# A transformer step on eight cores: the end copies on ScalarE, the slab stores earlier, the slots of the weight ring refilled out of turn

## The chip, the cores and the metric

The kernel runs on the 8 cores of one Trainium2 chip, one program on each core. The metric is device time in microseconds of the slowest core.

## What is computed

One inference step of a decoder layer with post-norm, for a prompt of 256 tokens and for 8 sequences of 4 new tokens each, in fp32. D_MODEL is 2048, D_FF 5632, HEAD_DIM 64.

```python
h = in_proj(x, w_in)               # q/k/v of mixer A, q/k/v of three groups of mixer B, two gates
oa = window attention of mixer A   # 16 query heads, 2 kv heads, window 128, sinks
ob = dilated attention, 3 groups   # windows (128,1) (512,4) (2048,16), 8 heads each, joined by denominators
mix = (sigmoid(ga) * (oa @ w_oa) + sigmoid(gb) * (ob @ w_ob)) @ w_out
h = layer_norm(ALPHA * x + mix)
gate, up = split(h @ w_ffn_in)
y = layer_norm(ALPHA * h + (silu(gate) * up) @ w_ffn_out)
...
# for the 8 sequences the caches are appended to:
kv_all = concatenate([cache, new k and v rows]);  returned: kv_all[:, DEC_SEQ:]
```

The last line matters here: besides `y` the kernel returns each cache shifted by four rows. Per sequence (one on each core) these are 124 rows of caches a and b1, 508 rows of b2 and 2044 rows of b3, with 1024 floats in each row of a b cache (a key half and a value half of 512) and 256 in a row of cache a. So most of a cache is copied from DRAM to DRAM.

## The kernel before

Each core handles 32 prompt tokens (every eighth) and one of the sequences, 36 rows, and reads all the weights. The weights come as a stream of 125 **chunks**, 2 MB each in most cases, through a ring of six SBUF slots `raw0` to `raw5` (`RING`, `CHUNKS`), and TensorE multiplies each as it lands.

- Chunks 0 to 41 (`STREAM`) are the input projection: 4 chunks for each group of columns. Chunks 28 to 31 are the last key/value group (`G_KVQA`, 1.5 MB each), 32 to 41 two of the gates. Among these lie two chunks that hold no weights: 34 (`C_KEYS`) and 40 (`C_VALUES`) are **slabs**, the rows of caches b2 and b3 that attention reads, keys in the one, values in the other (2.03 MB each, in runs of 2 KB). They are used by TensorE and are also stored from the slot to the new caches. The rows next to them in the caches are what the copies move.
- Chunks 42 to 47 are the merge matrices, 48 to 55 `w_out`, 56 to 99 `w_ffn_in`, 100 to 119 `w_ffn_out`, 120 to 124 its tail in smaller parts.

**SP** issues all these loads in order (L363 to L397). Chunk c goes to slot c % 6 and waits until chunk c - 6 is used up: TensorE counts `chunk_used` up after each chunk's last matmul. Where chunk c - 6 was a slab (c is 40 or 46), SP waits in addition for `kept_out`, the semaphore of the slab stores (L370, L371). Chunk 40 is the values slab itself, since 34 and 40 share slot 4. A wait of SP holds back all loads behind it. At the end SP stores `y` in two halves (L400) and waits for them.

**GpSimd** (`pool`) issues the small loads, and the output stores and copies, in a fixed order: `shift(first, last)` issues the **pieces** of the cache copy, from DRAM to DRAM, each after a certain chunk is used (`SHIFT_AT`). There are 18 pieces: `ca` (0.127 MB), `c1` (0.508 MB) and 16 of `c3` (0.393 MB, as 16 runs of 24 KB). Ten are issued in the middle, and eight at the end, once chunk 122 has landed (L488 to L490). Between them GpSimd copies the query tiles `QBD` and `QAS` (L465, L470) that the sample logits read, issues the six `kvb` stores and `kva` (L475, L476), the keys stores and the values stores (`store_kept`, L442, four DMAs each) and the load of `LNR`. Last it waits for all pieces and all slab stores.

**ScalarE** evicts PSUM banks, computes the exponentials and sigmoids; its last step is `root(1)`, which loads the table of Sqrt, and waits for VectorE's variance. **TensorE** waits for each chunk (`chunk(c)`), and does the attention's small matmuls between halves of chunks by the table `between`: with the keys slab (chunk 34) the turned keys, half of chunk 35, then the sample logits, which read `QAS`.

Of the kernel before, what the change touches and what calls it, by code (L numbers as in the profile page):

```python
# [24 lines left out]
P = 128  # L25
# [3 lines left out]
DB, DS = 8, 4  # L29
# [19 lines left out]
RING = 6  # L49
# [13 lines left out]
G_V1Q1, G_Q2K1, G_V3K3, G_V2K2, G_Q3QA, G_KVQA, G_GATE = range(7)  # L63
# [29 lines left out]
CHUNKS = C_TAIL + len(F2_TAIL)  # L93


S_NEW = P
S_B2 = S_NEW + BG * DS
# [7 lines left out]
NG = P - 1  # L105
# [6 lines left out]
PIECES = [("ca", 16, 1984, 0, 1984), ("c1", 16, 7936, 0, 7936)] + C3_RUNS  # L112
SHIFT_AT = (16, 18, 20, 22, 25, 28, 42, 44, 46, 48)

# [62 lines left out]
def build(nc, a, o):  # L177
# [3 lines left out]
    with ExitStack() as ctx:  # L181
# [94 lines left out]
        def sem(name):  # L276
            return ctx.enter_context(nc.semaphore(name))
# [8 lines left out]
        tz_out, kv_out, copy_out, y_out = sem("tz_out"), sem("kv_out"), sem("copy_out"), sem("y_out")  # L286
        kept_out = sem("kept_out")

# [19 lines left out]
        def landed(c):  # L308

            return 16 * sum(KEPT_IN.get(n, 1) for n in range(c % RING, c + 1, RING))  # L310

# [6 lines left out]
        def kept(c):  # L318

            return raw[c % RING][:, :].rearrange("p (g t e) -> p g t e", g=2, t=DS)  # L320

# [23 lines left out]
        def _(sp):  # L345
# [8 lines left out]
            def load_kept(c, kv):  # L354

                for g, name in enumerate(("c2", "c3")):
                    for first, last in SPREAD:
                        p = slice(first, last)
                        sp.dma_start(kept(c)[p, g], kept_rows(a[name], g, kv, p)).then_inc(raw_in[c % RING], 16)
                    if kv:  # L360
                        sp.dma_start(kept(c)[NG:P, g], a["cv23"][g, 0:1]).then_inc(raw_in[c % RING], 16)

            xa = a["xa"].rearrange("(m k) (q s) t e -> m (k q) (s t) e", k=2, s=2)  # L363
            for c in range(CHUNKS):
# [3 lines left out]
                if c >= RING:  # L368
                    sp.wait_ge(chunk_used, c - RING + 1)
                if c - RING in (C_KEYS, C_VALUES):  # L370
                    sp.wait_ge(kept_out, 64 if c - RING == C_KEYS else 128)  # L371
                if c in (C_KEYS, C_VALUES):
                    load_kept(c, int(c == C_VALUES))
                    continue
                dst = raw[c % RING][:, :]
                pair = dst.rearrange("p (k e) -> p k e", k=2)
# [16 lines left out]
                else:  # L393
                    half, m, first, sets = F2_TAIL[c - C_TAIL]
                    src = a["w_f2_tail"][half].rearrange("(m k) (q s) e -> m (k q) s e", k=2, s=2)[m][:, first:first + sets, :]
                    dst = dst[:, 0:D // 2 * sets].rearrange("p (s e) -> p s e", s=sets)
                sp.dma_start(dst, src).then_inc(raw_in[c % RING], 16)  # L397
            for b in range(2):
                sp.wait_ge(y_done, b + 1)
                sp.dma_start(o["y"][b], Y[0:M + T, b, :]).then_inc(y_out, 16)  # L400
            sp.wait_ge(y_out, 32)


        @block.gpsimd
        def _(pool):
# [17 lines left out]

            def shift_piece(name, runs, step, first, n):

                src, dst = (bass.AP(t.tensor, t.offset + first, [[step, runs], [1, n]]) for t in (a[name], o["new_" + name]))
                pool.dma_start(dst, src).then_inc(copy_out, 16)  # L427

            def shift(first, last):

                for n, c in enumerate(SHIFT_AT):
                    if first <= c < last:
                        pool.wait_ge(chunk_used, c)
                        shift_piece(*PIECES[n])

            def store_kept(c, kv):

                pool.wait_ge(raw_in[c % RING], landed(c))
                for g, name in enumerate(("c2", "c3")):
                    for first, last in SPREAD:  # L440
                        p = slice(first, last)
                        pool.dma_start(kept_rows(o["new_" + name], g, kv, p), kept(c)[p, g]).then_inc(kept_out, 16)  # L442

# [15 lines left out]
            for g, job, when in ((1, 3, G_V3K3), (0, 4, G_V2K2), (2, 6, G_Q3QA)):  # L459
                shift(shifted, USED[when])  # L460
                shifted = USED[when]
                pool.wait_ge(turn_copied, job)
                for par in range(2):
                    q = slice(64 * par, 64 * par + 64)
                    nc.gpsimd.tensor_copy(QBD[q, g, :, DS * par:DS * par + DS], QBT[g][q, :, OWN:T]).then_inc(qbd_done, 1)  # L465
            pool.wait_ge(turn_copied, 7)
            for t in range(2):
# [3 lines left out]

            shift(shifted, USED[G_KVQA])
            pool.wait_ge(own_copied, COPIED[G_KVQA])
# [3 lines left out]

            store_kept(C_KEYS, 0)
            shift(USED[G_KVQA], USED_CV)
# [4 lines left out]
            shift(USED_CV, C_F1)  # L484

            pool.wait_ge(raw_in[(CHUNKS - 3) % RING], landed(CHUNKS - 3))
            for piece in PIECES[len(SHIFT_AT):]:
                shift_piece(*piece)  # L488
            pool.wait_ge(copy_out, 16 * len(PIECES))
            pool.wait_ge(kept_out, 128)  # L490


        @block.scalar
        def _(act):
# [72 lines left out]
            for i in range(FP):  # L567
                gate_and_up(i)
                sigmoid(i)
                if i == 0:  # L570
                    gain_copies(4, 8)
            root(1)

# [225 lines left out]
        def _(pe):  # L799
# [9 lines left out]
            def chunk(c):  # L809
                pe.wait_ge(raw_in[c % RING], landed(c))  # L810
                return raw[c % RING]

# [476 lines left out]
```

## Time and profile before

| | us |
|---|---|
| median of three runs | 851.62 |
| lowest, highest | 849.53, 860.03 |
| the profiled execution, slowest core | 848.97 |
| its span, core 5 (spans of the 8 cores: 835.8 to 847.1) | 847.1 |
| TensorE matmul busy in the span | 669.5 (79%) |
| DVE, ACT, POOL busy | 58.9, 39.9, 40.1 |

The span is the time from the first to the last instruction of the slowest core; the profiled execution's own time is 1.9 us more. The trace is of that one execution, and all its times are counted from the start of the span. The whole kernel moves 270.68 MB by DMA on each core, of which 12.09 MB are written to HBM. Of DMA a profile shows the issue (an instruction on SP, GpSimd or ScalarE) and the semaphore at landing; "DMA share" is the mean busy share of the core's 16 DMA engines and can come out a little over 1. GB/s counts a copied byte once.

### The profile page before, as it was taken

How to read it: one execution, taken by the hardware profiler on the slowest of the kernel's cores; microseconds unless marked ns; L12 is line 12 of the kernel's file. 1: busy time of each engine (PE TensorE's matmuls, PEld its weight loads, DVE VectorE, ACT ScalarE, POOL GpSimd, SP SyncE). 2: the span in 40 equal slices, each digit the busy share in tenths (PEclk: the TensorE clock that was granted, in tenths of full speed). 3: DMA queues.
4: the chain of work that ended last, by engine and by line, in shares of the span. 5: the costliest groups of instructions: out<-in, count | busy, mean ns of one | idle time of the engine just before them, and what ended most of it. 6: DMA issues, size and time to landing. Idle time of an engine off the chain costs nothing.

```text
span 847.1 us, 6186 instructions; the slowest of 8 cores (835.8 to 847.1 us)
## 1 busy us (share of the span) xinstructions
PE 669.5 (79%) x2772; PEld 244.0 (29%) x2772; DVE 58.9 (7%) x167; ACT 39.9 (5%) x78; POOL 40.1 (5%) x87
## 2 busy tenths in 40 slices
PE   3999999697899999988879777757668677577680
PEld 0233333232344557333222222212222223222220
DVE  0010001010014210010020000000000000000001
ACT  0002000000002100000101000000000000000000
POOL 2006000000003010000000000000000000000010
PEclk9999999999899986999989998999998999988995
DMA  8999999999999799999999999999999999999986
GB/s 264 334 320 301 325 333 335 285 320 312 339 244 324 272 273 334 296 310 326 342 347 343 346 333 342 345 347 341 344 343 342 347 337 344 341 347 342 340 275 149
DMA packets 30566, 270.68 MB, mean 320 GB/s; under 512 B 7593, under 2 KB 9796, under 8 KB 14008
## 3 DMA queue, kind: packets, MB, share of 16 engines
q1 hardware_dynamic: 22972, 256.29, 91.3%
q0 software_dynamic: 3440, 13.98, 5.7%
q10 hardware_dynamic: 4128, 0.02, 0.3%
q8 instruction: 22, 0.36, 0.2%
q14 instruction: 4, 0.03, 0.0%
HBM read 265.11 MB, written 12.09 MB: 327 GB/s over the span
## 4 chain that ended last, share of the span: by engine, by line
DMA 55%; PE 41%; DVE 2%; issue 0%; SPq 0%
PE bank L801 40%; DMA raw<-in_w_f 38%; DMA raw<-in_w_pairs 10%; DMA raw<-in_w_out 8%; PE bank L804 1%; DVE U L778 0%; DVE X L785 0%; DVE STATS L767 0%; DVE KT L694 0%; DVE Y L785 0%; DVE SA L678 0%; SPq L367 0%; DVE MV L769 0%; DVE VAR L774 0%; DVE KT L693 0%
## 5 line engine op out<-in xcount | busy, mean ns | idle before, releaser
L801 PE MATMUL bank<-raw,X1T 128*64 128x512 f32 x704 | 182.2, 666 | 68.5 <-DMA raw<-in_w_f 68.4
L801 PE MATMUL bank<-raw,XA 128*64 128x512 f32 (+3 forms) x480 | 167.8, 578 | 22.5 <-DMA raw<-in_w_pairs 22.5
L801 PE MATMUL bank<-raw,XQ 128*64 128x512 f32 x416 | 135.7, 665 | 8.5 <-DMA raw<-in_w_pairs 8.5
L801 PE MATMUL bank<-raw,HT 128*64 128x512 f32 x352 | 91.4, 666 | 38.4 <-DMA raw<-in_w_f 38.4
L801 PEld LDWEIGHTS bank<-raw,X1T 128*64 128x64 f32 x704 | 51.7, 151 | 190.8 <-DMA raw<-in_w_f 96.6
L801 PEld LDWEIGHTS bank<-raw,XA 128*64 128x64 f32 (+1 forms) x480 | 56.6, 160 | 123.7 <-issue 97.4
L801 PEld LDWEIGHTS bank<-raw,HT 128*64 128x64 f32 x352 | 31.0, 151 | 97.7 <-issue 96.7
L801 PEld LDWEIGHTS bank<-raw,XQ 128*64 128x64 f32 x416 | 33.4, 149 | 71.7 <-issue 59.9
L801 PE MATMUL bank<-raw,MIXT 128*64 128x512 f32 x128 | 33.0, 656 | 11.7 <-DMA raw<-in_w_out 10.5
L427 POOL DMA_DIRECT2D out_new_c<-in_c x17 | 8.3, 491 | 534.7 <-DMA raw<-in_w_f_tail 449.1
L801 PE MATMUL bank<-raw,OAT 128*64 128x512 f32 x64 | 28.3, 595 | 0.0
L794 DVE TENSOR_TENSOR HP<-bank,SG 128x256 f32<-128x256 f32 x11 | 4.7, 424 | 261.2 <-ACT SG L564 261.2
L801 PEld LDWEIGHTS bank<-raw,MIXT 128*64 128x64 f32 x128 | 10.4, 149 | 33.1 <-issue 31.1
L801 PE MATMUL bank<-raw,OBT 128*64 128x512 f32 x32 | 14.6, 598 | 0.0
L558 ACT ACTIVATE Z<-bank 128x512 f32<-128x512 f32 x11 | 6.6, 597 | 169.0 <-PE bank L801 169.0
L767 DVE BATCH_NORM_STATS2 STATS<-bank 128x6 f32<-128x512 f32 x4 | 2.7, 694 | 169.1 <-PE bank L801 169.1
L801 PEld LDWEIGHTS bank<-raw,OAT 128*64 128x64 f32 x64 | 8.5, 137 | 16.5 <-issue 16.3
L801 PEld LDWEIGHTS bank<-PTS,raw 128*128 128x128 f32 x64 | 11.0, 273 | 1.3 <-issue 1.3
L801 PE MATMUL bank<-PTS,raw 128*128 128x8 f32 x64 | 11.1, 317 | 0.0
L801 PE MATMUL bank<-LNR,HALF 2*128 2x512 f32 x16 | 9.0, 640 | 0.0
L804 PEld LDWEIGHTS bank<-ident,Z 128*128 128x128 f32 x44 | 6.1, 207 | 9.2 <-issue 9.2
L539 ACT ACTIVATE LNG<-bank 128x512 f32<-128x512 f32 x8 | 4.8, 597 | 77.3 <-PE bank L801 77.3
(198 smaller groups left out, 236.3 us busy)
## 6 DMA issues: line engine op xcount, KB each, us to landing
raw<-in_w_f SPq DMA_DIRECT2D x64, 2048.0 KB, 32.9
raw<-in_w_pairs SPq DMA_DIRECT2D x20, 2048.0 KB, 31.0
raw<-in_w_gates SPq DMA_DIRECT2D x16, 2048.0 KB, 28.2
raw<-in_w_out SPq DMA_DIRECT2D x8, 2048.0 KB, 32.6
raw<-in_w_merge SPq DMA_DIRECT2D x6, 2048.0 KB, 25.0
out_new_c<-in_c POOLq DMA_DIRECT2D x16, 384.0 KB, 9.1
raw<-in_w_kvqa SPq DMA_DIRECT2D x4, 1536.0 KB, 30.9
raw<-in_c SPq DMA_DIRECT2D x4, 896.0 KB
```

The costliest lines, as they stand in the source:

```text
L427: pool.dma_start(dst, src).then_inc(copy_out, 16)
L539: nc.scalar.activation(LNG[:, n // 2, n % 2, :], bank[6 + n % 2][:, :], ACT.Copy).then_inc(gain_copied, 1)
L558: nc.scalar.activation(Z[:, i % 2, :], bank[i % 2][:, :], ACT.Copy).then_inc(z_copied, 1)
L767: ins = nc.vector.bn_stats(STATS[:, b, :], bank[4 + b][:, :])
L794: link(nc.vector.tensor_tensor(HP[:, i % 2], gu[:, :, 0:M], SG[:, i % 2], ALU.mult))
L801: return nc.tensor.matmul(out, lhsT, rhs, start=start, stop=stop, **kw)
L804: return nc.tensor.transpose(out, in_, ident[q, q])
```

## The change

Four edits are made together.

1. `SLOT` replaces c % 6. The list `FREED` says in which order slots are given back: chunk c (from 6 on) takes the slot of chunk `FREED[c - 6]`, and each slab stands two places later in that list. So chunks 40 and 41 take the slots of 35 and 36, and 42 that of the keys slab; 46 and 47 take those of 41 and 42, and 48 that of the values slab.
2. GpSimd issues the keys stores before the `QAS` copies and the `kvb` stores. Keys and values have semaphores of their own.
3. `SHIFT_AT` has 14 places instead of 10, so 4 pieces remain for the end.
4. Those four are issued by ScalarE between its last sigmoid and `root(1)`, on the same condition (chunk 122 landed). GpSimd no longer waits for anything at its end; SP waits for all pieces beside `y`.

```diff
+FREED = list(range(CHUNKS - RING))
+for c in (C_VALUES, C_KEYS):
+    FREED.insert(c + 2, FREED.pop(c))
+SLOT = list(range(RING))
+for c in FREED:
+    SLOT.append(SLOT[c])
...
-SHIFT_AT = (16, 18, 20, 22, 25, 28, 42, 44, 46, 48)
+SHIFT_AT = (16, 18, 20, 22, 24, 26, 28, 30, 35, 37, 42, 44, 46, 48)
...
-        kept_out = sem("kept_out")
+        kept_out = [sem("keys_kept_out"), sem("values_kept_out")]
+        late_copy_out = sem("late_copy_out")
...
-            return 16 * sum(KEPT_IN.get(n, 1) for n in range(c % RING, c + 1, RING))
+            return 16 * sum(KEPT_IN.get(n, 1) for n in range(c + 1) if SLOT[n] == SLOT[c])
+
+        def run_pair(name, runs, step, first, n):
+
+            return [bass.AP(t.tensor, t.offset + first, [[step, runs], [1, n]]) for t in (o["new_" + name], a[name])]
...
                 if c >= RING:
-                    sp.wait_ge(chunk_used, c - RING + 1)
-                if c - RING in (C_KEYS, C_VALUES):
-                    sp.wait_ge(kept_out, 64 if c - RING == C_KEYS else 128)
+                    last = FREED[c - RING]
+                    sp.wait_ge(chunk_used, last + 1)
+                    if last in (C_KEYS, C_VALUES):
+                        sp.wait_ge(kept_out[int(last == C_VALUES)], 64)
...
-                sp.dma_start(dst, src).then_inc(raw_in[c % RING], 16)
+                sp.dma_start(dst, src).then_inc(raw_in[SLOT[c]], 16)
             for b in range(2):
                 sp.wait_ge(y_done, b + 1)
                 sp.dma_start(o["y"][b], Y[0:M + T, b, :]).then_inc(y_out, 16)
+            sp.wait_ge(copy_out, 16 * len(SHIFT_AT))
+            sp.wait_ge(late_copy_out, 16 * (len(PIECES) - len(SHIFT_AT)))
             sp.wait_ge(y_out, 32)
...
+            shift(shifted, USED[G_KVQA])
+            store_kept(C_KEYS, 0)
             pool.wait_ge(turn_copied, 7)
             for t in range(2):
                 for kv in range(KVH):
                     q = slice(64 * kv, 64 * kv + 64)
                     nc.gpsimd.tensor_copy(by4(QAS[q, kv, 16 * t:16 * t + 16]), QAT[t][q, :, OWN:T]).then_inc(qbd_done, 1)
 
-            shift(shifted, USED[G_KVQA])
             pool.wait_ge(own_copied, COPIED[G_KVQA])
...
-            store_kept(C_KEYS, 0)
             shift(USED[G_KVQA], USED_CV)
             store_kept(C_VALUES, 1)
             pool.wait_ge(chunk_used, USED_CV)
             pool.wait_ge(kv_out, 16 * 7)
             pool.dma_start(LNR[:, :, :, :], a["lnr"]).then_inc(late_in, 16)
             shift(USED_CV, C_F1)
-
-            pool.wait_ge(raw_in[(CHUNKS - 3) % RING], landed(CHUNKS - 3))
-            for piece in PIECES[len(SHIFT_AT):]:
-                shift_piece(*piece)
-            pool.wait_ge(copy_out, 16 * len(PIECES))
-            pool.wait_ge(kept_out, 128)
...
                 sigmoid(i)
                 if i == 0:
                     gain_copies(4, 8)
+            act.wait_ge(raw_in[SLOT[CHUNKS - 3]], landed(CHUNKS - 3))
+            for piece in PIECES[len(SHIFT_AT):]:
+                act.dma_start(*run_pair(*piece)).then_inc(late_copy_out, 16)
             root(1)
```

On SP's queue, where the values slab (chunk 40, `in_c` and `in_cv`) and the loads behind it stand; `raw_49` to `raw_54` are the six slots. Before:

```order
L397 DMA raw_52<-in_w_gates 128x4096 [waits chunk_used]
L359 DMA raw_53<-in_c 112x4x512 [waits kept_out,chunk_used]
...
L397 DMA raw_54<-in_w_gates 128x4096 [waits chunk_used]
L397 DMA raw_49<-in_w_merge 128x2x2048 [waits chunk_used]
L397 DMA raw_50<-in_w_merge 128x2x2048 [waits chunk_used]
L397 DMA raw_51<-in_w_merge 128x2x2048 [waits chunk_used]
L397 DMA raw_52<-in_w_merge 128x2x2048 [waits chunk_used]
L397 DMA raw_53<-in_w_merge 128x2x2048 [waits kept_out,chunk_used]
```

And with the change:

```order
L412 DMA raw_52<-in_w_gates 128x4096 [waits chunk_used]
L373 DMA raw_54<-in_c 112x4x512 [waits chunk_used]
...
L412 DMA raw_49<-in_w_gates 128x4096 [waits chunk_used]
L412 DMA raw_53<-in_w_merge 128x2x2048 [waits keys_kept_out,chunk_used]
L412 DMA raw_50<-in_w_merge 128x2x2048 [waits chunk_used]
L412 DMA raw_51<-in_w_merge 128x2x2048 [waits chunk_used]
L412 DMA raw_52<-in_w_merge 128x2x2048 [waits chunk_used]
L412 DMA raw_49<-in_w_merge 128x2x2048 [waits chunk_used]
L412 DMA raw_53<-in_w_merge 128x2x2048 [waits chunk_used]
L412 DMA raw_54<-in_w_out 128x4096 [waits values_kept_out,chunk_used]
```

The wait for the keys stores has moved two loads down, from chunk 40 to 42, and that for the values stores from 46 to 48; the order of the loads is the same.

On GpSimd's queue, from the last `QBD` copies on. Before:

```order
L465 COPY QBD<-TT 64x4x4
L470 COPY QAS<-TT 64x16 [waits turn_copied]
L470 COPY QAS<-TT 64x16 x3
L427 DMA out_new_c<-in_c 16x6144 [waits chunk_used]
L475 DMA out_kvb<-NAT 36x512 [waits own_copied]
L475 DMA out_kvb<-NAT 36x512 x5
L476 DMA out_kva<-NAT 36x256
L442 DMA out_new_c<-raw_53 448x1x512 [waits raw_in4]
```

And with the change:

```order
L477 COPY QBD<-TT 64x4x4
L446 DMA out_new_c<-in_c 16x6144 [waits chunk_used] x2
L454 DMA out_new_c<-raw_53 448x1x512 [waits raw_in4]
L454 DMA out_new_c<-raw_53 60x1x512
L454 DMA out_new_c<-raw_53 112x4x512
L454 DMA out_new_c<-raw_53 15x4x512
L484 COPY QAS<-TT 64x16 [waits turn_copied]
L484 COPY QAS<-TT 64x16 x3
L488 DMA out_kvb<-NAT 36x512 [waits own_copied]
```

The keys stores and the pieces of chunks 28 and 30 now stand ahead of the `QAS` copies, and the seven output stores behind them.

## Rows read from the trace of the kernel before

**Rows 1.** The page: the slowest core, and GB/s in 40 slices of 21.2 us.

```profile
span 847.1 us, 6186 instructions; the slowest of 8 cores (835.8 to 847.1 us)
...
GB/s 264 334 320 301 325 333 335 285 320 312 339 244 324 272 273 334 296 310 326 342 347 343 346 333 342 345 347 341 344 343 342 347 337 344 341 347 342 340 275 149
```

**Rows 2.** The page: the chain that ended last, by engine.

```profile
DMA 55%; PE 41%; DVE 2%; issue 0%; SPq 0%
```

**Rows 3.** Stretches: PE, PEld, DVE, ACT, POOL busy (count), PEclk, DMA share, GB/s.

```profile
195.00:210.00 15.00, 9.73 (x42) 3.05 (x40) 0.69 (x1) 0.00 (x0) 0.49 (x1) 0.89 0.99 299
...
280.00:310.00 30.00, 30.00 (x210) 15.39 (x208) 5.41 (x17) 4.12 (x11) 0.00 (x0) 0.83 0.77 228
350.00:424.00 74.00, 62.28 (x260) 23.95 (x257) 3.52 (x8) 3.88 (x6) 1.16 (x3) 0.95 1.00 322
445.00:821.80 376.80, 269.85 (x1076) 86.75 (x1074) 9.33 (x22) 15.96 (x29) 0.00 (x0) 0.91 1.00 341
```

**Rows 4.** The same view, stretches of one microsecond.

```profile
290.00:291.00 1.00, 1.00 (x9) 0.55 (x9) 0.91 (x2) 0.98 (x5) 0.00 (x0) 1.00 0.59 242
...
297.00:298.00 1.00, 1.00 (x12) 0.84 (x11) 0.00 (x0) 0.00 (x0) 0.00 (x0) 1.00 0.00 0
```

**Rows 5.** Waits of SP: us in total, times, longest.

```profile
SPq L371 <- DMA out_new_c<-raw: 39.1, 2, 28.3
...
SPq L181 <- DMA out_y<-Y: 10.8, 1, 10.8
...
SPq L181 <- PEq L181: 4.7, 1, 4.7
```

**Rows 6.** SP's timeline: start and length (us), line, issues merged.

```profile
238.17 30.06 SPq L397 DMA_DIRECT2D raw<-in_w_gates  x5
296.62 1.89 SPq L359 DMA_DIRECT2D raw<-in_c  x2
...
334.70 0.37 SPq L397 DMA_DIRECT2D raw<-in_w_merge  x1
```

**Rows 7.** GpSimd's timeline: slab stores (four each) and the end pieces.

```profile
268.30 2.61 POOL L442 DMA_DIRECT2D out_new_c<-raw  x4
311.01 2.51 POOL L442 DMA_DIRECT2D out_new_c<-raw  x4 [40.10 <-DMA raw<-in_cv]
...
821.83 3.83 POOL L427 DMA_DIRECT2D out_new_c<-in_c  x8 [449.09 <-DMA raw<-in_w_f_tail]
```

**Rows 8.** The closing instructions (durations in ns), and `y`'s issue in the timeline.

```profile
L181 POOLq DRAIN  x1: 5705/5705/5705, 841.1 to 841.1; - x1
L181 SPq COMPARE_BRANCH  x1: 33/33/33, 842.2 to 842.2; - x1
...
829.60 1.75 SPq L400 DMA_DIRECT2D out_y<-Y  x2
```

**Rows 9.** The pieces from 800 us on: issue (ns), and time to landing.

```profile
L427 POOL DMA_DIRECT2D out_new_c<-in_c x8: 486/486/488, 821.8 to 825.2; - x8
...
DMA to landing us min/median/max: 6.6/13.2/15.8
```

**Rows 10.** Stretches around the start of the end pieces, columns as in rows 3.

```profile
822.00:824.00 2.00, 2.00 (x12) 0.75 (x10) 0.70 (x1) 0.00 (x0) 2.00 (x5) 1.00 0.17 49
824.00:826.00 2.00, 1.62 (x8) 0.23 (x4) 0.34 (x1) 0.00 (x0) 1.65 (x4) 0.90 1.07 184
```

**Rows 11.** ScalarE's timeline: its two DMAs, the last table load, and SD.

```profile
38.92 28.63 ACTq L512 DMA_DIRECT2D KN<-in_ck  x2
...
700.70 1.28 ACT L544 ACT_TABLE_LOAD   x1
...
827.96 0.29 ACT L546 ACTIVATE SD<-VAR,EPSC 128x1 f32<-128x1 f32 x1 [125.76 <-DVE VAR L774]
```

**Rows 12.** TensorE's timeline: chunks 35 and 36 (halves), and chunk 41.

```profile
285.81 3.65 PE L801 MATMUL bank<-raw,XQ 128*64 128x512 f32 x16
...
290.42 1.94 PE L801 MATMUL bank<-raw,XQ 128*64 128x512 f32 x8
...
334.33 6.47 PE L801 MATMUL bank<-raw,XQ 128*64 128x512 f32 x16
```

More of the change, by code:

```diff
@@ L318, in kept @@
         def kept(c):
-            return raw[c % RING][:, :].rearrange("p (g t e) -> p g t e", g=2, t=DS)
+            return raw[SLOT[c]][:, :].rearrange("p (g t e) -> p g t e", g=2, t=DS)
         def halves(job):
@@ L358, in load_kept @@
                         p = slice(first, last)
-                        sp.dma_start(kept(c)[p, g], kept_rows(a[name], g, kv, p)).then_inc(raw_in[c % RING], 16)
+                        sp.dma_start(kept(c)[p, g], kept_rows(a[name], g, kv, p)).then_inc(raw_in[SLOT[c]], 16)
                     if kv:
-                        sp.dma_start(kept(c)[NG:P, g], a["cv23"][g, 0:1]).then_inc(raw_in[c % RING], 16)
+                        sp.dma_start(kept(c)[NG:P, g], a["cv23"][g, 0:1]).then_inc(raw_in[SLOT[c]], 16)
             xa = a["xa"].rearrange("(m k) (q s) t e -> m (k q) (s t) e", k=2, s=2)
@@ L374, in _ @@
                     continue
-                dst = raw[c % RING][:, :]
+                dst = raw[SLOT[c]][:, :]
                 pair = dst.rearrange("p (k e) -> p k e", k=2)
@@ L422, in bias @@
                 pool.dma_start(dst, bass.AP(tz_dram.tensor, head * TZ_ALL + first, rows)).then_inc(bias_in, 16)
-            def shift_piece(name, runs, step, first, n):
-                src, dst = (bass.AP(t.tensor, t.offset + first, [[step, runs], [1, n]]) for t in (a[name], o["new_" + name]))
-                pool.dma_start(dst, src).then_inc(copy_out, 16)
             def shift(first, last):
@@ L433, in shift @@
                         pool.wait_ge(chunk_used, c)
-                        shift_piece(*PIECES[n])
+                        pool.dma_start(*run_pair(*PIECES[n])).then_inc(copy_out, 16)
             def store_kept(c, kv):
-                pool.wait_ge(raw_in[c % RING], landed(c))
+                pool.wait_ge(raw_in[SLOT[c]], landed(c))
                 for g, name in enumerate(("c2", "c3")):
@@ L441, in store_kept @@
                         p = slice(first, last)
-                        pool.dma_start(kept_rows(o["new_" + name], g, kv, p), kept(c)[p, g]).then_inc(kept_out, 16)
+                        pool.dma_start(kept_rows(o["new_" + name], g, kv, p), kept(c)[p, g]).then_inc(kept_out[kv], 16)
             for j in range(4):
@@ L809, in chunk @@
             def chunk(c):
-                pe.wait_ge(raw_in[c % RING], landed(c))
-                return raw[c % RING]
+                pe.wait_ge(raw_in[SLOT[c]], landed(c))
+                return raw[SLOT[c]]
             def bias_table():
```

## Prediction, made before the changed kernel ran

> **What bounds the kernel now.** I read the page first. The GB/s row by slices lies near 340 from the middle of the span on, with one low pair of slices (272, 273) and a low tail (275, 149) [rows 1]. The chain of waits agrees: 55% DMA, 41% TensorE [rows 2]. So this is a weight stream. What counts is how long its 16 engines stand idle, and what else is put through them.
>
> The table by stretch sizes it [rows 3]: 341 GB/s with weights alone (445 to 821.8 us), 322 and 299 GB/s in two stretches where copy pieces run beside weights, and 0.77 of the engines' time between 280 and 310 us. The finer stretches show the hole: share 0.59 at 290 us and 0.00 at 297 [rows 4]. SP's waits name its cause: SP waited 39.1 us for `out_new_c<-raw`, the slab stores, 28.3 us of it in one wait [rows 5]. SP's timeline shows this wait end at 296.62 us, where the values slab goes out; the last weight issue ahead of it belongs to the group that ends at 268.2 [rows 6]. GpSimd issued the keys stores at 268.30 [rows 7]: they landed 28.3 us later, and by then the five loads issued ahead had all landed. TensorE felt nothing at once (it is busy all 30 us of that stretch [rows 3]), since it was working through slots already landed, but of the 377 us from 445 on it is busy for 270 only [rows 3], and the chain there is DMA, so each microsecond lost at 290 comes back there.
>
> The tail is the second place. GpSimd issues eight copy pieces from 821.83 on [rows 7]; `y` is issued at 829.60 and 831 and SP gets it only at 842.2, a wait of 10.8 us [rows 5, 8]. Landing times of 6.6 to 15.8 us after the issue put the last piece at 825.2 + 15.8 = 841.0 us [rows 9]. Then SP waits 4.7 us more: GpSimd's DRAIN runs from 841.1 for 5.705 us [rows 5, 8].
>
> **The change, part by part.**
>
> *Tail: eight pieces become four, GpSimd leaves the end.* Copy data moves from 824 us on (DMA share 0.17 before, 1.07 after) [rows 10], so eight pieces take 841.0 - 824.0 = 17.0 us, 2.1 us each. I give ScalarE's four the same start, 2.2 us after their release at 821.8, and the same price: 821.8 + 2.2 + 8.4 = 832.4 us. TensorE's and VectorE's last steps are untouched, so `y`'s second half is issued at 831.3. How long an unhindered `y` takes no row shows. Below it is bounded by 1.2 us, its lag behind the last copy (842.2 - 841.0), and above by 6.6, the quickest landing of a piece [rows 9]; nearer to the lag, since it is half a piece and has no DMA descriptors made by GpSimd, I take 3.0: 834.3, and 0.3 for SP's last steps: 834.6. GpSimd issues its last middle piece 449.09 us before 821.83 [rows 7] and now waits for nothing after, so its DRAIN lies far under the stream; were it to lie at the end all the same, 4.7 us would come back. Tail: 847.1 - 834.6 = 12.5 us gained, 8.9 (with 6.6) to 13.3 (copies done, `y` 1.2 behind).
>
> *ScalarE's own time.* It wakes at 821.8, issues four DMAs, then loads the Sqrt table (1.28 us) and must be at SD at 827.96 [rows 11]. That leaves 4.8 us for four issues. GpSimd's take 0.49 us each [rows 7]; ScalarE's only two DMAs took 28.63 us together [rows 11], but each has 2048 runs of one element (16 x 128), where a piece has 16 runs. I take 0.5 and charge nothing; at 1.5 each the end would move 1.3 us. Nothing else is queued behind them.
>
> *Four more pieces in the middle.* The list goes from ten to fourteen places; 25 becomes 24 and 26, and 30, 35, 37 are new, all ahead of chunk 41. The stream is saturated there, so a piece is not hidden: it costs its bytes and what it slows. In 350 to 424 us, with three pieces, (341 - 322) x 74 = 1.41 MB are missing, 4.1 us, 1.4 us a piece, and its own 0.393 MB at 341 GB/s is 1.15: 2.5 us. The dearest stretch is 195 to 210 us, with one piece: 42 x 15 = 0.63 MB, 1.85 + 1.15 = 3.0 [rows 3]. The cheapest thinkable is 1.15. I take 2.5: four cost 10.0 us (4.6 to 12.0). The Trainium skill prices this lower: DMA: Bandwidth & Descriptors (Anatomy of one DMA, SWDGE path) fits a DMA as 2.0 us plus bytes over 436 GB/s, of which only the second part adds up in a queue, an estimated 0.9 us a piece and 3.6 us for four. The stretches above do not agree, but none of them isolates a piece.
>
> *The hole at 290 us.* Two edits bear on it. Stores first: the keys stores no longer wait behind QAS and seven output stores. They cannot start before the slab has landed, and three pieces now ahead of it (the added one of 24 and 26; 28, which GpSimd held back behind QAS, now at its place; 30) cost it 7.5 us, so they start about where they did. With nothing of GpSimd's queued ahead of them they should take nearer to the values stores' 23.7 us (311.01 to 334.7) than 28.3 [rows 6, 7]: landed near 291. Out of turn: chunks 40 and 41 now take the slots of 35 and 36, each released one chunk later than in turn but with no store to wait for. The end of chunk 35 is at 287.6 (the first half of 285.81's group), of chunk 36 at 292.3 [rows 12]; before, SP was free for them at 296.62 and after [rows 6]. Chunk 42, which wants the keys slot, follows at 292 to 294. Meanwhile the queue that ran dry at 290 holds 7.5 us more of pieces, so it lasts to 297. The values slab arrives in it at 288: the hole closes whole. Its size is (1 - 0.77) x 30 = 6.9 us. What is late next: chunks 46 and 47 wait for one chunk more than before (SP can issue 46 when chunk 41 is done, at 334.33 + 6.47 = 340.8 [rows 12], not at 334.7 [rows 6]), over a queue that then holds some 10 us; no hole. QAS comes after the keys stores' 2.61 us, about 270; the sample logits that read it are in TensorE's order behind the turned keys, which need the same slab, and half of chunk 35: nothing. The `kvb` stores and LNR go later and nothing near waits for them.
>
> Sum: +10.0 - 6.9 = +3.1 us for the moment at which the last weights land (-2.3 to +5.1), -12.5 for what follows. In all **-9.4 us** (-15.6 to -3.8). On the profiled execution, 848.97 us with a span of 847.1, that is 839.6. The median of the runs is 851.62, 2.65 above it; I add half of that: **841 us**.
>
> **Rivals.**
>
> *Pieces nearly free.* If the middle has slack that share 1.0 conceals (the engines are counted busy while they wait for memory), four pieces cost 1.15 us each: 4.6 - 6.9 - 12.5 = -14.8, 835.5 us. For it: in 350 to 424 us TensorE was busy for 62.28 of 74 [rows 3], so part of the bytes missing there may be TensorE's pace and not the pieces'. Against: the share was 1.00 all that time. By the page's 0.9 us named above it would be 834.5.
>
> *The queue runs dry again, or the hole only moves.* If the keys stores land late because they now compete with more pieces, SP stands at chunk 42 in place of 40; or slots given back one chunk later leave nothing queued near 341 us. The pieces' 10.0 us then stand against no gain in the middle: -2.5, 847.8 us; with pieces at 3.0 and `y` at 6.6, +12.0 - 8.9 = +3.1, 853.4 us, slower than before. It decides from a keys store of over 31 us (267 + 31 = 298), against 28.3 and 23.7 seen.
>
> *Too few engines on ScalarE's queue.* A piece at the end moves 0.393 MB in 2.1 us over 16 engines, 11.7 GB/s each. If ScalarE's queue spread a DRAM to DRAM piece over n engines only, four would take 134/n us; below n = 7 the end is later than now, and at n = 1 by some 115 us. A piece is 16 runs, and SP's weights of 128 rows reach 341 GB/s, which speaks against it. The Trainium skill (DMA: Bandwidth & Descriptors, why a DMA increments its semaphore by 16) lets the slowest dimension set the number, 16 for such a piece; no run here shows it.
>
> *GpSimd's DRAIN stays at the end* for another reason than its waits: -4.7, 845.6 us.
>
> **Chances.** Forecast 0.64, nearly free 0.12, dry again 0.17, few engines 0.03, DRAIN stays 0.04. Two per cent, about what a measurement of this kernel can tell from no change, is 834.6 or 868.7 us. Below 834.6 lie half of the nearly free case and the forecast's edge: 0.10. Above 868.7 lies few engines: 0.03. Within: 0.87. The range is 833 to 850: the forecast's bounds with 1 to 2 us of run to run, the nearly free case nearly whole, and the better part of dry again; it leaves out under 0.2.
>
> **What would show it.** In the changed profile: SP's wait for keys kept under 3 us and none over 10; share near 1 in 280 to 310; the last weights' release at 823 to 826 against 821.8; `y` landing within 4 us of its issue; no GpSimd DRAIN after 800; the tail from the release of the copies to the end 13 us, not 25. A release at 820 or earlier means that pieces were nearly free; one at 830 that the hole stayed. What would make the forecast wrong above all is the price of a piece beside weights, taken from averages over long stretches, and `y`'s own time.

## The result, and the profile after

The changed kernel takes 842.32 us (median of 7 runs, 839.8 the lowest) against 851.6 for the kernel before. Set against each other the ratio is 0.9891, with a 95% interval of 0.987 to 0.9913: 9.3 us faster, 7.4 to 11.1. That is 1.1%, clear of no change, and 841 had been forecast. In this text all effects are given by such ratios, which leave out executions in which one die ran slow, times 851 us.

The page of the profiled execution (slowest core, GB/s in slices, chain by engine):

```profile
span 844.5 us, 6185 instructions; the slowest of 8 cores (834.3 to 844.5 us)
...
GB/s 251 331 320 307 314 338 330 303 298 328 300 276 300 321 275 338 270 295 316 335 344 342 346 343 348 344 327 331 346 341 343 348 343 345 342 331 345 343 344 177
...
DMA 57%; PE 40%; DVE 2%; issue 0%; SPq 0%
```

Of the two low slices of [rows 1] (272, 273) one is gone (321). The other, from 296 to 317 us, is as low as before (275), and a new one (270) stands two slices later. This execution took 846.34 us, 4.0 more than the median, so it is no good measure of how far the last weights moved; a second profile of the same kernel (below) serves for that.

SP's waits, where [rows 5] had 39.1, 10.8 and 4.7 us:

```profile
SPq L386 <- DMA out_new_c<-raw: 4.3, 1, 4.3
SPq L418 <- DMA out_y<-Y: 2.6, 1, 2.6
...
SPq L190 <- PEq L190: 0.2, 1, 0.2
```

All three long waits went. But the keys stores did not become quicker. On GpSimd's and SP's timelines:

```profile
267.62 2.67 POOL L454 DMA_DIRECT2D out_new_c<-raw  x4 [26.94 <-DMA raw<-in_c]
...
307.06 41.57 SPq L412 DMA_DIRECT2D raw<-in_w_merge  x5
```

They were issued from 267.62 us on, and SP's wait for them ended at 307.06: 39.4 us, where the kernel before took 28.3 [rows 5]. Only the last 4.3 us of it held SP, since chunks 40 and 41 no longer stand behind this wait.

The stretches that answer to [rows 3] (columns as there), with one at 332 us that the experiments turn on:

```profile
280.00:310.00 30.00, 30.00 (x190) 16.00 (x191) 5.41 (x17) 4.12 (x11) 0.50 (x1) 0.72 1.00 294
332.00:344.00 12.00, 12.00 (x53) 10.69 (x55) 0.54 (x3) 0.00 (x0) 0.54 (x1) 0.50 0.99 336
350.00:424.00 74.00, 63.08 (x264) 24.20 (x262) 4.18 (x8) 3.88 (x6) 1.46 (x3) 0.95 0.99 311
```

The share between 280 and 310 us rose from 0.77 to 1.00: by this measure the hole of [rows 4] is closed. The bytes rose from 228 to 294 GB/s and not to the 341 of weights alone; a full share does not mean full speed. The end, as [rows 8, 9] show it for the kernel before: GpSimd's and SP's DRAIN, ScalarE's four issues with the time to landing, and in the timeline the issues and SD:

```profile
L190 POOLq DRAIN  x1: 11242/11242/11242, 382.0 to 382.0; - x1
...
L190 SPq DRAIN  x1: 13/13/13, 844.3 to 844.3; - x1
```

```profile
L580 ACTq DMA_DIRECT2D out_new_c<-in_c x4: 587/596/612, 831.5 to 833.4; - x4
...
DMA to landing us min/median/max: 5.1/7.3/8.3
```

```profile
831.50 2.48 ACTq L580 DMA_DIRECT2D out_new_c<-in_c  x4
837.44 0.29 ACT L552 ACTIVATE SD<-VAR,EPSC 128x1 f32<-128x1 f32 x1 [1.93 <-DVE VAR L783]
839.08 2.41 SPq L415 DMA_DIRECT2D out_y<-Y  x2
```

The last piece lands at 833.4 + 8.3 = 841.7 us at the latest, `y` 2.6 us after SP began to wait, at 844.1, and the span ends at 844.5: 13.0 us from the release of the copies to the end, where it was 847.1 - 821.8 = 25.3. GpSimd's DRAIN is even longer than before, 11.2 us, but at 382 us nobody waits for it.

So the tail gave 12.3 us on the slowest cores of the two profiles (10.5 in the mean of the eight cores, below). The whole gave 9.3. By the difference the last weights must come some 3 us later in a common execution (1 us by the mean), and the sum of the forecast (+3.1 and -12.5) seems right in each part. The experiments show that the first part was right for the wrong reasons.

### The profile page after: what moved, and what is told of

Its sections match the earlier page's. It is cut to its first block, busy times and chain, and to the rows that moved or that the text cites. A ratio compares the mean times of both kernels' runs of the same rounds, so it can differ in the third digit from the quotient of the medians.

```text
span 844.5 us, 6185 instructions; the slowest of 8 cores (834.3 to 844.5 us)
## 1 busy us (share of the span) xinstructions
PE 677.7 (80%) x2772; PEld 249.0 (29%) x2772; DVE 58.5 (7%) x167; ACT 39.9 (5%) x78; POOL 38.2 (5%) x83
## 4 chain that ended last, share of the span: by engine, by line
DMA 57%; PE 40%; DVE 2%; issue 0%; SPq 0%
PE bank L810 39%; DMA raw<-in_w_f 37%; DMA raw<-in_w_pairs 10%; DMA raw<-in_w_out 8%; DMA raw<-in_w_f_tail 2%; PE bank L813 1%; DVE U L787 0%; DVE X L794 0%; DVE STATS L776 0%; DVE KT L703 0%; DVE Y L794 0%; DVE SA L687 0%; SPq L381 0%; DVE VAR L783 0%; DVE MV L778 0%
## 5 line engine op out<-in xcount | busy, mean ns | idle before, releaser
L810 PE MATMUL bank<-raw,X1T 128*64 128x512 f32 x704 | 185.4, 676 | 68.8 <-DMA raw<-in_w_f 68.8
L810 PE MATMUL bank<-raw,HT 128*64 128x512 f32 x352 | 90.8, 664 | 34.6 <-DMA raw<-in_w_f 34.2
L810 PE MATMUL bank<-raw,MIXT 128*64 128x512 f32 x128 | 33.6, 665 | 11.4 <-DMA raw<-in_w_out 11.1
L810 PEld LDWEIGHTS bank<-PTS,raw 128*128 128x128 f32 x64 | 13.7, 332 | 1.6 <-issue 1.6
L810 PE MATMUL bank<-PTS,raw 128*128 128x8 f32 x64 | 13.8, 361 | 0.0
L446 POOL DMA_DIRECT2D out_new_c<-in_c x13 | 6.4, 495 | 117.4 <-PE bank L810 117.4
```

Of the source, the lines that this page charges most:

```text
L446: pool.dma_start(*run_pair(*PIECES[n])).then_inc(copy_out, 16)
L810: return nc.tensor.matmul(out, lhsT, rhs, start=start, stop=stop, **kw)
```

## The experiments

Twelve kernels ran, five rounds each, in three groups, each group against its own runs of the kernel before. The profile of e11 is not used. "Release" is the landing of chunk 122, after which the end copies go out, and "tail" the time from there to the end; both are means over the 8 cores of the one profiled execution, and an execution's release moves by some us from one to the next. For the kernel before they are 818.8 and 23.1 us. In e1, which leaves everything ahead of the release as it was, the release is 2.3 us earlier: a difference of that size between two profiles says nothing.

| kernel | pieces middle + end | slots given back out of turn | ratio to before (95%) | us | release | tail |
|---|---|---|---|---|---|---|
| the change | 14 + 4 ScalarE | both slabs | 0.9891 (0.987 to 0.9913) | -9.3 | 826.9 | 12.6 |
| the change again | 14 + 4 ScalarE | both | 0.99 (0.9868 to 0.9932) | -8.5 | 821.0 | 12.5 |
| e1 tail only | 10 + 8 ScalarE | none | 0.995 (0.9925 to 0.9976) | -4.3 | 816.5 | 20.0 |
| e2 middle only | 10 + 8 GpSimd | both | 0.9988 (0.9967 to 1.0008) | -1.0 | 815.6 | 23.2 |
| e3 pieces only | 14 + 4 GpSimd | none | 0.9949 (0.9928 to 0.9971) | -4.3 | 825.4 | 14.4 |
| e4 four left out | 10 + 4 ScalarE | both | 0.9825 (0.9788 to 0.9861) | -14.9 | 817.8 | 12.5 |
| e9 keys out of turn | 10 + 8 GpSimd | keys only | 0.9939 (0.9918 to 0.9961) | -5.2 | 815.4 | 24.0 |
| e5 in turn | 14 + 4 ScalarE | none | 0.989 (0.9864 to 0.9915) | -9.4 | 822.0 | 12.8 |
| e6 stores late | 14 + 4 ScalarE | both | 0.9903 (0.9872 to 0.9934) | -8.3 | 824.1 | 12.8 |
| e10 | 14 + 4 ScalarE | keys only | 0.9883 (0.9864 to 0.9902) | -10.0 | 822.8 | 12.7 |
| e7 | 12 + 6 ScalarE | both | 0.9866 (0.9842 to 0.989) | -11.4 | 818.5 | 15.3 |
| e11 | 12 + 6 ScalarE | keys only | 0.9856 (0.982 to 0.9891) | -12.3 | | |
| e12 | 10 + 8 ScalarE | keys only | 0.9904 (0.9876 to 0.9932) | -8.2 | 816.0 | 20.6 |

**e1, the tail alone.** The changed kernel with slots in turn, ten places and the stores where they were:

```diff
-for c in (C_VALUES, C_KEYS):
-    FREED.insert(c + 2, FREED.pop(c))
...
-SHIFT_AT = (16, 18, 20, 22, 24, 26, 28, 30, 35, 37, 42, 44, 46, 48)
+SHIFT_AT = (16, 18, 20, 22, 25, 28, 42, 44, 46, 48)
...
-            shift(shifted, USED[G_KVQA])
-            store_kept(C_KEYS, 0)
             pool.wait_ge(turn_copied, 7)
...
+            shift(shifted, USED[G_KVQA])
             pool.wait_ge(own_copied, COPIED[G_KVQA])
...
+            store_kept(C_KEYS, 0)
             shift(USED[G_KVQA], USED_CV)
```

> Only the end is changed: all eight end pieces go out from ScalarE and SP alone waits; slots in turn, stores late, ten pieces in the middle. My working (the tail is copy time plus GpSimd's DRAIN): the release stays where it was, the copies still take some 17 us, y lands behind them, and the DRAIN's 4.7 us go: -4.7 us. Rival (the late y came from GpSimd's queue of descriptors, not from the amount of copying): y lands within 4 us of its issue also with eight pieces, -8 to -10 us. Second rival (a piece is quicker from ScalarE's queue, 1.2 us instead of 2.1): copies done 9 to 10 us after the release, -9 us or more.

It gave -4.3 us. Its waits of SP:

```profile
SPq L416 <- DMA out_y<-Y: 10.5, 1, 10.5
...
SPq L188 <- PEq L188: 0.2, 1, 0.2
```

and its copies:

```profile
L578 ACTq DMA_DIRECT2D out_new_c<-in_c x8: 603/612/1126, 818.8 to 824.1; - x8
...
DMA to landing us min/median/max: 4.6/11.2/15.0
```

`y` is as late as before (10.5 us, [rows 5] had 10.8) though no descriptor comes from GpSimd, and eight pieces are done at 824.1 + 15.0 = 839.1, 20.3 us after the first issue (19.2 before). Both rivals fall. What ScalarE's issue and SP's waits bring by themselves is the DRAIN: 4.7 us became 0.2. `y` is late because copies are in front of it.

**e2, the two slab edits alone.** As e1, but with `FREED` and the early keys stores of the change, and the end of the kernel before (GpSimd issues the eight pieces and waits).

```diff
-            act.wait_ge(raw_in[SLOT[CHUNKS - 3]], landed(CHUNKS - 3))
-            for piece in PIECES[len(SHIFT_AT):]:
-                act.dma_start(*run_pair(*piece)).then_inc(late_copy_out, 16)
...
+            pool.wait_ge(raw_in[SLOT[CHUNKS - 3]], landed(CHUNKS - 3))
+            for piece in PIECES[len(SHIFT_AT):]:
+                pool.dma_start(*run_pair(*piece)).then_inc(copy_out, 16)
+            pool.wait_ge(copy_out, 16 * len(PIECES))
+            for kv in range(2):
+                pool.wait_ge(kept_out[kv], 64)
```

> Only the two edits on the slabs: slots refilled out of turn and the keys stores ahead of QAS and the kvb stores; ten pieces in the middle and eight at the end from GpSimd, as before. My working: the hole at 290 us closes, share near 1 in 280 to 310, the last weights and the end come 6.9 us earlier. Rival (the hole is worth less than its size, since while one core stands idle the core beside it on the same memory reads faster, as the 400 GB/s stretches show): -1 to -4 us. Rival (the hole only moves): 0.

It gave -1.0 us, with an interval that holds zero. The hole at 290 us closed, and the same view shows where it went (columns as in [rows 3]):

```profile
280.00:310.00 30.00, 30.00 (x196) 15.63 (x187) 6.25 (x19) 4.12 (x11) 2.54 (x4) 0.89 1.00 311
332.00:344.00 12.00, 12.00 (x42) 4.50 (x42) 0.54 (x3) 0.60 (x1) 1.06 (x2) 0.75 0.66 208
336.00:340.00 4.00, 4.00 (x16) 1.18 (x14) 0.00 (x0) 0.60 (x1) 0.52 (x1) 0.75 0.24 92
```

Chunk 45, the last issued before it, landed 4.1 us earlier than before (341.1 against 345.2, mean over the cores), then the DMA engines stood at a share of 0.24 for four microseconds, since chunk 46 must now wait for chunk 41. The mean share of all cores in 332 to 344 is 0.73, where it was 1.00. At chunk 57 only 2.2 us were left (426.2 against 428.4).

The other rival, that the core beside an idle one reads faster, has its marks in the same trace. In 340 to 344 us one core of each pair (0 and 1, 2 and 3, and so on) moves little and the other more than the 341 GB/s of [rows 3]. Cores 0 and 1:

```profile
340.00:344.00 4.00, 4.00 (x21) 1.38 (x18) 0.00 (x0) 0.60 (x1) 0.52 (x1) 1.00 0.35 90
340.00:344.00 4.00, 4.00 (x18) 1.47 (x18) 0.69 (x1) 0.00 (x0) 0.00 (x0) 1.00 0.99 414
```

The other pairs have 401 beside 221 GB/s, 414 beside 270 and 399 beside 162. So a hole on one core is probably worth less than its length on the clock. No run isolates this.

**e3, the pieces alone.** The list of fourteen places with the slots in turn, the stores late and the end on GpSimd; against the kernel before:

```diff
-SHIFT_AT = (16, 18, 20, 22, 25, 28, 42, 44, 46, 48)
+SHIFT_AT = (16, 18, 20, 22, 24, 26, 28, 30, 35, 37, 42, 44, 46, 48)
```

> Only the list of places is changed: fourteen pieces in the middle, four at the end from GpSimd, which still waits there; slots in turn, stores late. My working: +10.0 us in the middle and -8.4 at the end, +1.6 us. If pieces are nearly free in the middle (1.15 us each): -3.8. If a piece costs 2.5 us at both ends of the move: 0. The hole may be fuller here, since more is queued when SP stands still: then up to 7 us less in the middle.

It gave -4.3 us where I had expected +1.6. The tail shrank as expected, from 23.1 to 14.4: 8.7 us for four pieces, 2.2 each. So the middle cost 8.7 - 4.3 = 4.4 us and not 10.0. GpSimd's DRAIN is still at the end here, and SP's wait for it is

```profile
SPq L188 <- PEq L188: 2.9, 1, 2.9
```

where [rows 5] had 4.7 (1.0 to 3.7 on the eight cores, against 2.9 to 4.7): with four pieces it starts sooner, while `y` is still under way.

**e4, four pieces left out.**

```diff
-SHIFT_AT = (16, 18, 20, 22, 24, 26, 28, 30, 35, 37, 42, 44, 46, 48)
+SHIFT_AT = (16, 18, 20, 22, 25, 28, 42, 44, 46, 48)
...
-            for piece in PIECES[len(SHIFT_AT):]:
+            for piece in PIECES[len(SHIFT_AT) + 4:]:
```

> The changed kernel without four of its pieces: ten in the middle at the old places, four at the end from ScalarE, and four pieces of the cache are not copied at all, so a part of the new cache is missing. Against the changed kernel it shows the price of four pieces in the middle. My working: 10.0 us less than the changed kernel, -19.4 against before. If pieces are nearly free there: 4.6 less, -14. If 3.0 each: 12 less, -21.

It gave -14.9 us, so four pieces in the middle cost 14.9 - 9.3 = 5.6 us (6.4 against the second run of the change): 1.4 to 1.6 us each, near the "nearly free" case. By the intervals of the two runs the sum is uncertain by some 4 us either way. Its trace shows what they had been laid over:

```profile
332.00:344.00 12.00, 12.00 (x45) 5.59 (x46) 0.54 (x3) 0.60 (x1) 1.06 (x2) 0.66 0.33 96
336.00:340.00 4.00, 4.00 (x12) 1.09 (x10) 0.00 (x0) 0.00 (x0) 0.00 (x0) 0.50 0.04 10
```

Without them the DMA engines are idle for two thirds of 12 us on this core (mean share of all cores 0.58). With them the same stretch has 0.99 in the changed kernel, above. So the pieces are probably paid in part with this idle time.

**e9, only the keys slab out of turn.** This is e2 with one word less:

```diff
-for c in (C_VALUES, C_KEYS):
+for c in (C_KEYS,):
     FREED.insert(c + 2, FREED.pop(c))
```

> The two slab edits alone again (ten pieces in the middle, eight at the end from GpSimd), but only the keys slab gives its slot back out of turn: chunks 46 and 47 wait as they did before, 46 for chunk 40 and the values stores. With both slabs out of turn the hole at 290 us closed (share 1.00) and a new one opened near 336 to 344 us (0.24 and 0.78 on core 3), where chunk 46 waited for chunk 41. Theory (the second hole took back what the first had given): share at 332 to 344 back near 1 and -5 to -7 us against before, so 4 to 6 us below the run with both slabs. Rival (an idle stretch is worth little, since TensorE paces the stream up to 349 us and the slots bound how far the loads run ahead): -1 to -2 us, as with both, and another hole somewhere before 360 us.

-5.2 us against -1.0, and the intervals (0.9918 to 0.9961, 0.9967 to 1.0008) do not meet. In its trace both places are full (core 1, the slowest):

```profile
280.00:310.00 30.00, 30.00 (x191) 15.07 (x185) 6.25 (x19) 4.12 (x11) 2.03 (x4) 0.85 1.01 299
332.00:344.00 12.00, 12.00 (x42) 3.69 (x39) 0.00 (x0) 0.60 (x1) 0.52 (x1) 0.79 1.01 319
```

What the second hole cost, however, no trace shows. Chunk 57 lands at 426.0 us here and at 426.2 in e2, chunk 122 at 815.4 and 815.6; in e4, whose middle is that of e2, chunk 57 lands at 428.9. The 4.2 us between e2 and e9 stand in the times alone, and that the second hole made them is likely, not shown.

**e5, e6 and the change again.** The changed kernel with slots in turn (the diff below); with the keys stores late (the last three hunks of e1's diff); and unchanged.

```diff
-for c in (C_VALUES, C_KEYS):
-    FREED.insert(c + 2, FREED.pop(c))
```

> The changed kernel with the slots refilled in turn (chunk 40 waits for the keys stores again); everything else as in the change. It prices the out-of-turn edit alone. If closing the hole at 290 us is worth its size: 5 to 7 us slower than the changed kernel, about -3 against before. Rival (the hole is worth little since the middle is paced by TensorE and the slots): 0 to 2 us slower, -8 to -9 against before.

> The changed kernel with the keys stores back behind QAS, the pieces and the kvb stores; slots out of turn. It prices the place of the stores alone. Expected: SP's wait at chunk 42 grows from 4.3 us by the 3 to 5 us that the seven stores take, with the queue full above it: 0 to 1 us slower than the changed kernel, -8 to -9 against before. Rival (the stores' place carries the gain): 3 us or more slower.

> The changed kernel itself, beside the three others on the same chip, so that they are compared with it and not only with the kernel before. Expected -9 to -10 us against before; if the profiled execution shown first (846.34 us) was a late one of its kind, its last weights now land nearer to 823 us than to 831.

The four ratios are 0.989, 0.9903, 0.99 and 0.9891: no difference that five rounds can tell. In the full change the order of the slots, which closes the visible hole, is worth nothing: in turn it is 0.1 to 0.9 us faster by the middle values, with intervals of 2 to 3 us each way. e5 keeps a wait for the keys stores of 26.7 us and has still a share of only 0.86 at 280 to 310:

```profile
280.00:310.00 30.00, 30.00 (x196) 15.82 (x194) 6.77 (x23) 4.12 (x11) 1.02 (x2) 0.75 0.86 269
332.00:344.00 12.00, 12.00 (x52) 9.60 (x53) 0.54 (x3) 0.00 (x0) 0.54 (x1) 0.52 1.00 337
```

and takes no longer. The second profile of the change has on the same core:

```profile
280.00:310.00 30.00, 30.00 (x189) 15.81 (x190) 5.42 (x17) 4.12 (x11) 0.51 (x1) 0.72 1.00 288
332.00:344.00 12.00, 12.00 (x51) 10.17 (x53) 0.54 (x3) 0.00 (x0) 0.54 (x1) 0.50 0.98 308
```

With the hole closed it moves (288 - 269) x 30 = 0.57 MB more in the first stretch, 1.7 us at 341 GB/s where the shares differ by 4.2 us, and (337 - 308) x 12 = 0.35 MB less in the second. So e5 makes up more than half of what it loses in its hole within 40 us. With the slots in turn the pieces are also cheaper: e5 lies 5.1 us below e1, of which the tail gives 20.0 - 12.8 = 7.2, so that four pieces cost 2.1 us there (4.4 by e3), against 5.6 to 6.4 out of turn.

In e6 SP's wait at chunk 42 is 12.0 us where the second profile of the change has 3.6, and nothing comes of it, the queue being full. The keys stores take 37.6 us in e6 and 36.7 in that profile, on the slowest cores: their place in GpSimd's order does not make them quicker. That second profile has spans of 830.6 to 835.6 us, and its copies start at 823.2 us on the slowest core, a mean release of 821.0: 2.2 us later than before. It is the better picture of the change than the first.

**e10, e11, e12 and e7, where the pieces should go.** All have the end of the change; the edits are the one of e9 (not in e7) and these:

```diff
-SHIFT_AT = (16, 18, 20, 22, 24, 26, 28, 30, 35, 37, 42, 44, 46, 48)
+SHIFT_AT = (16, 18, 20, 22, 25, 28, 30, 37, 42, 44, 46, 48)
```

for e11 and e7, and the old ten places for e12.

> The changed kernel, but only the keys slab gives its slot back out of turn (46 and 47 wait as in the kernel before). With ten pieces in the middle this order gave -5.1 us where both slabs gave -1.0. If the parts add: -9 to -10 for the change and 4 us more, -13. Theory (the middle has one stock of idle DMA time, some 5 to 7 us, which either an earlier stream or more pieces can use, not both): with four more pieces most of it is used already, so -9 to -11. A result at -13 would mean that the pieces and the order draw on different idle time.

> As the run before it, with twelve pieces in the middle and six at the end from ScalarE. Two pieces fewer in the middle give back 2 x 1.4 us (the price that leaving out four showed) to 2 x 2.5; at the end y of the four-piece kernels landed 2.5 us after its issue, with the last copy landed before that, so two more pieces have 0 to 2 us of room and then cost 1.6 each (8 pieces: tail 20.0 us; 4 pieces: 12.6). Expected 0 to 2 us below the fourteen and four of the same slot order: -10 to -12. Rival (at the end each piece costs its 1.8 us in full): equal to it or up to 1 us slower.

> As the two before it, with ten pieces in the middle and eight at the end from ScalarE. Sum of the parts measured alone: -5.1 for the slot order and the stores' place, -4.2 for ScalarE's end copies: -9.3. If the stock of idle time is one and four pieces in the middle used it as well as the earlier stream does, the three divisions (14 and 4, 12 and 6, 10 and 8) lie within 2 us of each other.

> The changed kernel with both slabs out of turn as it is, but twelve pieces in the middle and six at the end from ScalarE. In this slot order the second hole (332 to 344 us) takes what the pieces leave, so two pieces fewer in the middle give back little, 0 to 3 us, and the end costs 0 to 3: within 1.5 us of the changed kernel, -8 to -10. It says whether the division of the pieces matters by itself.

e10 gave -10.0 and not -13: the 4.2 us by which "keys only" beat "both" with ten pieces in the middle are 0.7 to 1.5 us with fourteen. That fits one stock of idle time, on which pieces and an earlier stream both draw. e7 and e11, twelve and six, gave -11.4 and -12.3: the fastest two, 2 to 3 us below the change; their intervals (0.9842 to 0.989, 0.982 to 0.9891) and that of the change (0.987 to 0.9913) overlap, so that this order of the divisions is likely, not settled. The reason is in the tails of ScalarE's kernels: 12.5 us with four end pieces, 15.3 with six, 20.0 and 20.6 with eight. By these few profiles the fifth and sixth cost 1.4 us each, the seventh and eighth 2.4 to 2.7. In e7 the last piece lands at

```profile
L580 ACTq DMA_DIRECT2D out_new_c<-in_c x6: 604/612/1397, 822.9 to 826.9; - x6
...
DMA to landing us min/median/max: 6.5/9.0/9.3
```

826.9 + 9.3 = 836.2 at the latest, and SP waits for `y` for 5.1 us instead of 2.6.

## Why the prediction was right, and where it was not

**The tail was right, in its sum and in nearly all of its parts.** 12.5 us were forecast and 12.3 measured on the slowest cores of the two profiles (25.3 to 13.0); 10.5 in the mean of the cores (23.1 to 12.6), since the slowest core before had the longest tail. A piece at the end: forecast 2.1 us, measured 2.2 (e3). `y` alone: taken as 3.0, measured 2.4 to 2.6. ScalarE's issue: taken as 0.5, measured 0.60, with 1.93 us to spare before SD. The DRAIN: forecast to leave the path, and it did; with eight pieces at the end that is worth 4.3 us (e1). With four it is worth less than the 4.7 us that the forecast set on a DRAIN that stays, since in e3 it holds SP for 2.9. The rival of few engines is refuted: four pieces have landed 10.2 us after their first issue. The rule of the Trainium skill that gives such a piece 16 engines (DMA: Bandwidth & Descriptors, why a DMA increments its semaphore by 16) agrees with that. The DRAIN that stays is refuted too.

**"Four cost 10.0 us" was too much: they cost 5.6 by e4** (6.4 against the second run), 4.4 by e3 and 2.1 by e5 against e1. The step that failed is the price from two stretches, 2.5 us from (341 - 322) x 74 and 3.0 from 195 to 210 us. It took every byte missing there for the pieces' doing, but such a rate varies from one execution to the next by more than was priced: with three or four pieces 350 to 424 us moved 322 GB/s before, 311 and 322 in the two profiles of the change and 318 in e4, and 195 to 210 us moved 314 GB/s with two pieces in the change where it had moved 299 with one [rows 3]. By e4 the price of a piece, 1.4 to 1.6 us, lies between the two ends that the forecast named (1.15 and 3.0); by the others, 1.1 and 0.5, under both. The 0.9 us that came from the Trainium skill (DMA: Bandwidth & Descriptors, Anatomy of one DMA) is nearer to all of them than my 2.5.

**"Landed near 291" was wrong.** The keys stores were to take nearer to 23.7 us than to 28.3, with nothing of GpSimd's queued ahead of them. They took 39.4 (36.7 in the second profile), and landed at 307.0. The step that failed is the price taken from the values stores. What slowed them is not isolated: e2, with ten pieces, has 34.6 us and e1 28.8. The mark of the rival "dry again", over 31 us, was passed, and still SP waited for only 4.3 us (under 3 was named as the sign), since chunks 40 and 41 were already out. The new order of the slots kept this error off SP's path; in e5, where SP stands for 26.7 us, the time is the same.

**"The hole closes whole: 6.9 us" was wrong as a gain.** The hole did close by the share (1.00), but in e2 this gave 1.0 us, and in the full change nothing that e5 can tell. The step that failed is the booking of the hole's whole length as time, because "each microsecond lost at 290 comes back there". The step "over a queue that then holds some 10 us; no hole" holds in the full change, where the four added pieces are in that queue. With ten pieces a second hole opens at 336 us, as the rival "the hole only moves" had it, by its second mechanism. e9, which undoes only this lateness, gets 5.2 us. Even that is less than the 6.9: at chunk 45 it was 2.7 us ahead (342.5 against 345.2), and at chunk 122 it was 3.4.

**The two errors had opposite signs, and probably one cause.** I added the hole's closing and the pieces' cost as if they were independent. The runs fit one stock of idle DMA time in 280 to 344 us that both share: TensorE is busy without a break there ([rows 3]; 30.00 of 30 and 12.00 of 12 us in every profile shown), and six slots bound how far the loads can run ahead of it. Whoever moves a load earlier or puts a piece in would spend from this stock. That pieces cost less where the hole is open (e3, e5) and that "keys only" gains less with fourteen pieces (e10) speaks for it. That e5 leaves 4.2 us of the stock unused and loses nothing says that it is not the whole account; the speed of the neighbour core and the lower speed at a full share stand beside it untested. So the pieces were priced 4 us too high or more and the hole 5.9 us too high (in the full change by about all of its 6.9: e5), and +3.1 came out near the +1 to +3 that the runs show: 2.2 by the release of the second profile, 12.3 - 9.3 = 3.0 by the slowest cores' tails, 10.5 - 9.3 = 1.2 by the mean. That the sum was right there is luck. What was paid in the change is: -4.3 for the end on ScalarE and SP, -4.3 for moving four pieces, -1.0 for the slabs, in sum -9.6, against -9.3 measured together. The near match is loose, as each part is uncertain by some 2 us, and the parts overlap: the tails of e1 and e3 give 3.1 and 8.7, that of the change 10.5.

Not tried was a ring of more slots, which would tell how much of the stock comes from the six slots and how much from TensorE's own pace. In 332 to 344 us TensorE, busy without a break, was granted a clock of 0.66 before and of 0.50 in the changed kernel, the lower of its two levels (1.2 GHz) throughout; what that did to the stream is open too.

## What to carry to other kernels

Idle time of a saturated resource that has the same cause (a ring of fixed depth behind an engine that never pauses) may be one account: do not book two edits against it, look for the next load whose release the edit makes later before counting a closed hole as gained, and read the GB/s beside the share. A queue's price per transfer is to be had by leaving transfers out, not from the difference of average rates of two unlike stretches. And at the end of a kernel, what an output has to queue behind and which engine's closing steps come last can be worth more than anything in the stream: here the tail became 10.5 to 12.3 us shorter, for 1 to 3 us paid in the stream.

## What the runs showed of the hardware

- GpSimd's closing DRAIN takes 5.7 us where GpSimd had waited for its pieces to land before it (5703 to 5705 ns on all cores before and in e2, e3 and e9), and 10.3 to 12.0 us right behind the issue of a piece (at 370 to 382 us in e1, e7 and the change); SP's takes 7 to 13 ns. It counts only where it is last.
- ScalarE issued four pieces in 0.60 us each; with six and eight pieces single issues took 1.4 us (e7) and up to 2.4 us (e12).
- The 16 DMA engines of a core, at a share of 0.99, moved 414 GB/s while the core beside it moved 90 (e2), and 288 GB/s at a share of 1.00 in 280 to 310 us (the second profile of the change), where the weights alone move 341 with all cores at work [rows 3].
- A small store queued behind copies of 24 KB runs does not slip in between them: `y`'s two stores of 200 KB took 10.5 us on SP's queue with eight pieces on ScalarE's, 5.1 with six and 2.6 with four.
- A DRAM to DRAM piece of 0.393 MB costs 1.4 to 2.7 us at the end, and more the more of them run on all cores together; whether it is issued by GpSimd or by ScalarE makes no difference that these runs show (eight pieces: 19.2 and 20.3 us from first issue to last landing on the slowest core).
